# A two-layer streaming encoder on one core: the order of ScalarE's two jobs in the rotated part of the projection

## What was changed

In the loop over the rotated tiles ACT rounds the slot's next unit of weights ahead of waiting for `halves` and copying the four quarters, where before it rounded behind the copies. Nothing else is changed.

```diff
                 with act.Fori(0, N_ROPE // 2):
                     for s in range(2):
                         ring.wait_used(act, s)
+
+                        ring.round_unit(act, s)
                         act.wait_ge(halves_used[s], 1)
                         act.sem_inc(halves_used[s], -1)
                         for q in range(4):
                             nc.scalar.activation(halves[32 * q:32 * q + 32, s, :], banks[s][32 * (q ^ 1):32 * (q ^ 1) + 32, :],
                                                  ACT.Copy).then_inc(halves_in[s], 1)
-                        ring.round_unit(act, s)
```

## What the kernel has to compute

```python
qa, ka, va, qb, kb, vb, qm, gate_pre = jnp.split(x @ w_in, offsets, axis=-1)
qa = rope(qa.reshape(b, s, A_Q_HEADS, HEAD_DIM), positions)
ka = rope(ka.reshape(b, s, A_KV_HEADS, HEAD_DIM), positions)
...
def rope(t, positions):
    ...
    t1, t2 = tf[..., :half], tf[..., half:]
    return jnp.concatenate([t1 * cos - t2 * sin, t2 * cos + t1 * sin], axis=-1)
...
x = layer_norm(ALPHA * x + merged @ w_out, ln1_g, ln1_b)
x = layer_norm(ALPHA * x + peer_ffn(x, w_query, sub_keys, u_tab, v_tab), ln2_g, ln2_b)
```

## Baseline

| | |
|---|---|
| median of 3 runs | 3964.01 us (3961.06 to 3964.55) |
| profiled execution | 3961.88 us |
| its span | 3960.1 us |
| busy: PE, DVE, POOL, ACT | 3328.9, 2499.1, 1745.1, 886.1 us |
| rotated part, layer 0 | about 82 to 150 us from the span's start |
| rotated part, layer 1 | about 2024 to 2090 us |
| ten rotated units of both layers | 80 copies of a quarter, 20 each of DVE's three operations |

### Profiler output for the unedited kernel

The page is one execution under the profiler, slowest core; times in us unless marked ns, Lnnn a source line. Parts: engine busy times, 40 slices in busy tenths (PEclk is TensorE's granted clock), DMA queues, the critical chain, the costliest instruction groups (busy, mean ns, idle before and its releaser), DMA issues. The chain is left out here.

```text
span 3960.1 us, 37374 instructions
## 1 busy us (share of the span) xinstructions
PE 3328.9 (84%) x11184; PEld 1858.0 (47%) x11184; DVE 2499.1 (63%) x6526; ACT 886.1 (22%) x2448; POOL 1745.1 (44%) x1323
## 2 busy tenths in 40 slices
PE   8987998999777877787779789989998777777776
PEld 5776886444333333333357678844443333333332
DVE  4336325777777777777650742287677777778775
ACT  2445221111111111111132633211111111111111
POOL 1334444344545445545424344434445454545452
PEclk9999998999999889999999999989999999999998
DMA  6221224999999999999922222279999999999997
GB/s 227 90 85 54 95 92 172 391 411 413 421 421 421 420 411 421 414 407 421 421 99 90 69 70 95 90 292 407 406 421 421 421 421 412 421 419 413 413 415 308
DMA packets 193826, 1218.96 MB, mean 308 GB/s; under 512 B 20576, under 2 KB 26736, under 8 KB 61696
## 3 DMA queue, kind: packets, MB, share of 16 engines
q0 software_dynamic: 147456, 1073.81, 65.8%
q1 hardware_dynamic: 43856, 135.90, 10.1%
q10 hardware_dynamic: 2352, 7.34, 0.5%
HBM read 1211.95 MB, written 9.48 MB: 308 GB/s over the span
## 5 line engine op out<-in xcount | busy, mean ns | idle before, releaser
L1280 POOL DMA_INDIRECT uv_ring<-uv_tab,idx_all x1024 | 1254.3, 1225 | 1375.6 <-PE psum L1567 1261.6
L1397 DVE CUSTOM_DVE_ANT_0 uv_ring<-uv_ring,x 128x1024 f32<-128x1024 f32 x1024 | 1234.0, 1223 | 574.2 <-DMA uv_ring<-uv_tab,idx_all 573.7
L1566 PE MATMUL psum<-uv_ring,diag 128*128 128x512 f32 x2048 | 1143.9, 642 | 452.1 <-ACT diag L1528 452.1
L1567 PE MATMUL psum<-uv_ring,diag 128*128 128x512 f32 x2048 | 1108.0, 624 | 0.0
L1566 PEld LDWEIGHTS psum<-uv_ring,diag 128*128 128x128 f32 x2048 | 396.4, 203 | 1026.3 <-ACT diag L1528 618.4
L1567 PEld LDWEIGHTS psum<-uv_ring,diag 128*128 128x128 f32 x2048 | 413.1, 202 | 536.9 <-issue 536.9
L1528 ACT ACTIVATE diag<-ident,weight 128x128 f32<-128x128 f32 x1024 | 341.2, 392 | 512.4 <-PE psum L1567 258.8
L1520 ACT ACTIVATE th<-z_in 128x4 f32<-128x4 f32 (+1 forms) x262 | 53.5, 204 | 1544.7 <-DVE z_in L1402 1544.6
L546 POOL TENSOR_TENSOR w_lo<-raw_mw,w_hi 128x1024 fp32r<-128x1024 f32 x96 | 230.0, 2396 | 325.5 <-POOLq L545 325.5
L1546 PE MATMUL psum<-xT,wq 128*128 128x512 f32 (+2 forms) x576 | 250.8, 554 | 13.5 <-DMA wq<-w_q 10.3
L546 POOL TENSOR_TENSOR y_lo<-raw_w,y_hi 128x1024 fp32r<-128x1024 f32 x56 | 134.4, 2400 | 227.2 <-POOLq L545 227.2
(11 more groups left out here) (203 smaller groups left out, 3638.0 us busy)
## 6 DMA issues: line engine op xcount, KB each, us to landing
raw_mw<-w_merge SPq DMA_DIRECT2D x96, 512.0 KB, 3.4
raw_w<-w_proj SPq DMA_DIRECT2D x56, 512.0 KB, 3.3
wq<-w_q SPq DMA_DIRECT2D x36, 576.0 KB, 8.0
uv_ring<-uv_tab,idx_all POOLq DMA_INDIRECT x1024, 16.8
wm<-w_mem SPq DMA_DIRECT2D x4, 2048.0 KB, 22.9
bias_rows<-bias_row ACTq DMA_DIRECT2D x1, 5120.0 KB, 20.7
bias_odd<-bias_rows SPq DMA_DIRECT2D x2, 2048.0 KB, 8.6
bias_even<-bias_rows SPq DMA_DIRECT2D x2, 1536.0 KB, 7.4
```

The source lines that it names most:

```text
L1280: nc.gpsimd.indirect_dma_start(ring[:, slot, :], None, uv_rows, bass.IndirectOffsetOnAxis(ap=idx_all[:, unit, k:k + 1], axis=0)).then_inc( ...
L1397: done = mark(nc.vector.tensor_tensor_reduce(u, u, tokens, 1.0, 0.0, ALU.mult, ALU.add, z[:, g % 2, k:k + 1]))
L1566: pe.matmul(acc(tile, 0), d, v[:, 0:512], start=False, stop=last)
L1567: pe.matmul(acc(tile, 1), d, v[:, 512:1024], start=False, stop=last).then_inc(row_free, 1)
```

## On the chip

About level: a run takes 0.12% less time than it did.

The changed kernel takes 3960.37 us (median of 20 runs) beside 3964.93 us for the kernel before (20 runs of the same comparison): a ratio of 0.9988 with a 95% interval of 0.9983 to 0.9994, that is 4.6 us faster, with an interval of about 2.4 to 6.7 us.

The account below looks back on a forecast made before the run. PE's idle gaps bound the rotated part, first on the weights, then on the bank. Four gaps give 2.9 us, minus 1.06 at the handover, 1.8 per layer, 3.7 in both: 3964.0 - 4 = 3960.0 us, range 3956.0 to 3964.2.

Parts of the forecast that it names:

- The last wait in the loop before: In the rotated loop, PE's short gaps of about 1.1 us, four per layer, end on the weights: copies, rounding, split.
- The bank as the last wait after: In the loop, rounding first takes 2.44 us off the weights' chain, adds 1.06 us to the bank's, which becomes last.
- The price at the handover: Where rotated tiles hand over to the next loop, the rounding precedes the bank's chain: 4.8 us idle become 5.85.
- the bank's release inside the loop: In the loop, 0.72 us from DVE's end to PE's start, so gaps shrink from 1.15 to about 0.4 us.
- a quicker case: In the loop, the bank's release is as quick as POOL's, 0.27 us: some 5.5 us gained.
- All of it reaches the end: The projection is chained to what follows by engine blocks, so the whole gain reaches the end, about 0.1%.
- The strongest case against it: In the loop, the longer bank chain leaves gaps at 1.1 us; the later handover, 2 x 1.06 us, remains: 3966.1 us.

## Review

### Why the prediction was right, with one size off

**The main cause of the outcome.** PE idled four times per layer in the rotated part because its next weights were late: they waited behind ACT's four copies (2.44 us). With the rounding first, those four gaps fell from about 1.13 to 0.15 us each, 3.9 us per layer, and the handover to the plain tiles became 1.04 us longer (4.79 to 5.83 us). The net is 2.85 us per layer, 5.7 us in both, and the whole time agrees: 4.6 us less, interval 2.4 to 6.7.

**The last wait in the loop before: right.** The prediction said that the gaps ended on copies, rounding and split, not on the bank. Without touching the order, a split cut to half its columns removed all but 0.3 us of a layer's gaps and brought the kernel from 3963.2 to 3954.1 us. DVE's addition, which the change also sped up from 2.44 to 0.69 us, is not on this path: with the shorter split PE restarted at 106.37 us, before the addition ended at 106.64, and in the kernel before at 109.79, before 110.06.

**The bank as the last wait after: right.** In the changed kernel the split ends at 104.38 us, DVE's second product, behind which the bank is freed, at 105.70, and PE restarts at 106.15. One reading in this step was not right: the prediction said that DVE reads the bank until then, but the second product reads `halves`; DVE's last read of the bank is the first product, done at 105.11 (104.42 + 0.69), and only the kernel's order holds the bank longer. Freeing it ahead of the second product was not tried. The changed kernel with the same shorter split had the same waits, 6.2 us in all, and the same 56.8 us between the first rotated tile's end and the first plain tile.

**The price at the handover: right in mechanism and size.** The prediction added the whole rounding, 1.06 us, to an idle time of 4.8 us and expected 5.85; it was 5.83. With the old order put back in the last pair alone it was 4.75 us again.

**The size that was off: the bank's release inside the loop.** The prediction took 0.72 us from DVE's second product to PE's start, read at the handover, and so a gap of 0.4 us and a net of 1.8 us per layer (3.7 us in both). Inside the loop the release took 0.45 us (105.70 to 106.15), the gap was 0.16 us, and the net was 2.85 us per layer. At the handover of the changed kernel it is still 0.68 us, so the number was right where it was read and was carried to a place where PE restarts sooner; which part of its way is shorter there is not shown. The prediction also named a quicker case, a release of 0.27 us, and gave it 5.5 us. That sum does not come out: with 0.27 us PE would restart at 108.61, the gaps of 1.15 us would vanish, and 4 x 1.15 - 1.06 is 3.5 us per layer, 7.1 us in both. The measured release lies between the two, and that 5.5 stands so near the measured 5.7 us is luck.

**All of it reaches the end: consistent, not shown to the microsecond.** The saved 5.7 us lie inside the interval of the total, but the interval is too wide to tell all of it from most of it, or the predicted 3.7 us from 5.7. So it is in part luck that 3960.0 us was predicted and 3960.37 measured: the sum's 3.7 us had been taken as 4, from a median of three runs (3964.0 us) that twenty runs put at 3964.93.

**The strongest case against it did not come.** It held that the longer bank chain would leave the gaps at 1.1 us and cost 2 us in all. A tile takes about 5.45 us of PE (24 matmuls, 0.227 us apart), and the bank's chain from a tile's end (100.52) to PE's restart (106.15) is 5.63 us, so it sticks out by no more than the 0.16 to 0.2 us that were seen.

### What to carry to other kernels

When one engine serves two chains of a double buffer, compare each chain with the time of the other slot's work: the job to put first is the one whose chain sticks out, as long as the other stays within that time. Then look at the loop's last iteration by itself, because PE waits for both banks there and no other tile hides the chain; the order that is right inside the loop can be wrong at its exit, where the old order in the last pair alone brought the idle time from 5.83 back to 4.75 us. The wait itself is the kernel's choice: in the changed kernel the first plain tile had its weights at 138.33 us and its own bank at 139.65, and PE, done at 139.98, stood until 145.81 for the other slot's bank. Putting that second wait behind the first plain tile was not tried. A release time read at a loop's exit (here 0.68 to 0.72 us) need not hold inside it (0.45 us).

### What the runs showed of the hardware

DVE's addition with both inputs in SBUF took 2.44 us when it began beside POOL's 2.41 us split, and 0.69 us when it did not; POOL's split was hardly slowed (2.41 us beside the addition, 2.39 us without it). In the kernel with the shorter split POOL ended at 106.10 and the addition at 106.64; in the kernel before POOL ended at 109.52 and the addition, begun at 107.62, at 110.06. Both times the addition ended 0.54 us behind the split, less than the 0.69 us that it takes alone, which fits an addition that mostly waits for the split to finish. The Trainium skill's "GPSIMD Engine Reference" (Specifications) names contention on the shared SBUF interfaces for VectorE instructions with two SBUF inputs; the trace agrees, with 2.44 against 0.69 us.

After 4.8 to 5.8 us without matmuls PE restarted with matmuls 0.43 us apart instead of 0.23, at a granted clock of 0.50, the lower of its two levels (1.2 GHz), and stayed there for 2.7 to 5.7 us. The same program showed both ends of that range. The Trainium skill's "TensorE: Matmul & The Clock Gate" (Part 1) says that the number of slow matmuls at a kernel's start varies from run to run; at this restart inside a kernel the two profiles of the kernel before show the same, with 2.7 and 5.7 us in the same layer.
